# The first feed-forward's up product on h times gain, with the inverse root mean square applied afterwards in PSUM

## What was changed

`fnet` no longer makes `rstd`: it leaves the sum of squares in that tile and ends. `feed_forward` splits h times gain instead (hi on ScalarE, lo with one operation on VectorE), without 1/rms. The first up step loops over the feature blocks outermost and fills both blocks together, so that each feature block is used as it comes. On TensorE the sum over features goes ahead of it, and the two products that spread 1/rms come after the sixth feature block. Each up block is then multiplied by `rstd` in place in PSUM (`scale`, one VectorE operation of 128x1024 for each of the 44 blocks), and the taps wait for that. The adds into h change places among the VectorE operations of a step.

```diff
@@ fnet
-        acc = b.sb("acc", [P, S])
+        acc = rstd
...
-                mean_root(act, s["ss"], by_token, ps[:, 7, :], eps, s["root"])
-                act.wait_ge(s["ss"], 2)
-                act.copy(rstd[:, :].rearrange("p (a b) -> p a b", a=2), ps[:, 4:6, :]).then_inc(s["root"], 1)
...
-                inverse_by_token(dve, s["root"], by_token, idn, sq[0], s["diag"])
...
-                pe.wait_ge(s["acc"], KT - 1)
-                sum_by_token(pe, ps[:, 7, :], acc, ones, s["ss"])
-                pe.wait_ge(s["diag"], 1)
-                to_all(pe, ps[:, 4:6, :], ones, sq[0], s["ss"])
@@ feed_forward: scalar
-                        act.wait_ge(s_up, 2 * j + i + 1)
+                        act.wait_ge(s_scl, 2 * j + i + 1)
...
-                split_up(0, 0, True)
                 for k in range(KT):
-                    act.wait_ge(s_y, k + 1)
-                    act.copy(n_hi[:, k, :], y[k % 4][:, :]).then_inc(s_nhi, 1)
+                    if k < 2:
+                        act.copy(w_hi[0][k][:, :, :], w[k][:, :, :]).then_inc(s_whi, 1)
+                    act.activation(n_hi[:, k, :], h[:, k, :], ACT.Copy, scale=gain[:, k:k + 1]).then_inc(s_nhi, 1)
+                    if k == 2:
+                        act.wait_ge(s_mem, 2)
+                        mean_root(act, s_first, by_token, dn[0], eps, s_root)
+                for hf in range(2):
+                    act.wait_ge(s_first, 2)
+                    act.copy(rstd[:, hf * HALF:(hf + 1) * HALF], dn[1 + hf][:, :]).then_inc(s_root, 1)
                 split_up(1, 1, True)
@@ gpsimd
-                split_up(0, 0)
-                for k in range(1, KT, 2):
-                    pool.wait_ge(s_nhi, k + 1)
-                    pool.tensor_tensor(n_lo[:, k, :], y[k % 4][:, :], f32(n_hi[:, k, :]), ALU.subtract).then_inc(s_nlo[1], 1)
+                pool.wait_ge(s_whi, 2)
+                pool.wait_ge(s_wlo, 1)
+                pool.tensor_tensor(w_lo[0][1][:, :, :], w[1][:, :, :], f32(w_hi[0][1][:, :, :]), ALU.subtract).then_inc(s_wlo, 1)
@@ tensor
-                up_product(0, 0, True)
+                pe.wait_ge(s_mem, 1)
+                sum_by_token(pe, dn[0], rstd, ones, s_first)
+                for k in range(KT):
+                    pe.wait_ge(s_nlo, k + 1)
+                    for i in range(2):
+                        pe.wait_ge(s_wlo, i + 1)
+                        for hf in range(2):
+                            cc = slice(hf * HALF, (hf + 1) * HALF)
+                            mm = three_passes(pe, up[i][:, hf, :], w_hi[0][i][:, k, :], w_lo[0][i][:, k, :], n_hi[:, k, cc],
+                                              n_lo[:, k, cc], k == 0, k == KT - 1)
+                        if k == KT - 1:
+                            mm.then_inc(s_up, 1)
+                    if k == 5:
+                        pe.wait_ge(s_even, 1)
+                        for hf in range(2):
+                            mm = pe.matmul(dn[1 + hf][:, :], ones[:, :], diag[:, hf * HALF:(hf + 1) * HALF], start=True, stop=True)
+                        mm.then_inc(s_first, 1)
                 up_product(1, 1, False)
@@ vector
+                def scale(j, i):
+                    flat = up[i][:, :, :].rearrange("p a b -> p (a b)")
+                    dve.wait_ge(s_up, 2 * j + i + 1)
+                    if j == 0:
+                        dve.wait_ge(s_root, 4)
+                    dve.tensor_tensor(flat, flat, rstd[:, :], ALU.mult).then_inc(s_scl, 1)
...
+                dve.wait_ge(s_whi, 1)
+                dve.tensor_tensor(w_lo[0][0][:, :, :], w[0][:, :, :], f32(w_hi[0][0][:, :, :]), ALU.subtract).then_inc(s_wlo, 1)
                 for k in range(KT):
-                    dve.scalar_tensor_tensor(y[k % 4][:, :], h[:, k, :], gain[:, k:k + 1], rstd[:, :], ALU.mult,
-                                             ALU.mult).then_inc(s_y, 1)
-                    if k % 2:
-                        dve.wait_ge(s_nhi, k)
-                        dve.tensor_tensor(n_lo[:, k - 1, :], y[(k - 1) % 4][:, :], f32(n_hi[:, k - 1, :]),
-                                          ALU.subtract).then_inc(s_nlo[0], 1)
+                    dve.wait_ge(s_nhi, k + 1)
+                    dve.scalar_tensor_tensor(n_lo[:, k, :], h[:, k, :], gain[:, k:k + 1], f32(n_hi[:, k, :]), ALU.mult,
+                                             ALU.subtract).then_inc(s_nlo, 1)
+                    if k == 3:
+                        dve.wait_ge(s_mem, 4)
+                        inverse_by_token(dve, s_root, by_token, idn, diag, s_even)
                 for j in range(FT):
                     i, u = j // 2 - 1, j % 2
+                    scale(j, 0)
                     convolve(j, u, 0)
+                    scale(j, 1)
                     if i >= 0:
                         add(i, 8 * u)
+                        add(i, 8 * u + 1)
                     convolve(j, u, 1)
                     if i >= 0:
-                        add(i, 8 * u + 1)
                         add(i, 8 * u + 2)
+                        add(i, 8 * u + 3)
                     gate(j, u)
-                    for g in range(8 * u + 3, 8 * u + 8) if i >= 0 else ():
+                    for g in range(8 * u + 4, 8 * u + 8) if i >= 0 else ():
                         add(i, g)
```

More of the change, by code:

```diff
@@ L201, in fnet @@
         ny_hi, ny_lo = (b.sb(n, [P, NS, P], F32R) for n in ("ny_hi", "ny_lo"))
-        om = acc[0:1, 0:FOLD + P]
+        om = b.sb("om", [1, FOLD + P])
         om_hi, om_lo = (b.sb(n, [1, FOLD + P], F32R) for n in ("om_hi", "om_lo"))
@@ L208, in fnet @@
         comb = b.sb("comb", [P, KN], F32R)
-        ones, idn = b.sb("ones", [P, P]), b.sb("idn", [P, P])
-        by_token = b.sb("by_token", [P, S // P])
         ps = b.ps("ps", [P, 8, HALF])
@@ L214, in fnet @@
                  "a_lo", "grp", "p_hi", "p_lo", "wn_hi", "wn_lo", "wf", "w_hi", "w_lo", "pw", "qw", "pe_n", "h1", "h2", "sqh", "acc",
-                 "ss", "root", "diag")
+                 )
         s = {n: b.sem(f"s_{n}") for n in names}
@@ L219, in fnet @@
         s_res = [b.sem(f"s_res{u}") for u in range(2)]
-        M_STAT, M_FOLD, M_MID, M_ALL = 2, 4, 6, 9
+        M_STAT, M_FOLD, M_MID = 2, 4, 6
         def pairs(t, rows=slice(0, P)):
@@ L279, in _ @@
                 pool.memset(om[:, :], 0.0).then_inc(s["mem"], 1)
-                pool.memset(ones[:, :], 1.0).then_inc(s["mem"], 1)
-                identity(pool, idn, s["mem"], 7)
                 pool.wait_ge(s["chi"], 2)
@@ L627, in _ @@
                     mm.then_inc(s["pe_n"], 1)
-                pe.wait_ge(s["mem"], M_ALL)
-                pe.wait_ge(s["acc"], KT - 1)
-                sum_by_token(pe, ps[:, 7, :], acc, ones, s["ss"])
-                pe.wait_ge(s["diag"], 1)
-                to_all(pe, ps[:, 4:6, :], ones, sq[0], s["ss"])
 def feed_forward(nc, sems, name, h, rstd, gain, n_hi, n_lo, w, w_in, w_out, c, saved, ahead):
@@ L654, in feed_forward @@
         eps = b.sb("eps", [P, 1])
-        y = [t[0][0], t[1][0], t[0][1], t[1][1]]
         sq, acc, diag = [t[0][0], t[1][0]], t[0][1], t[1][1]
@@ L659, in feed_forward @@
         s_mem = b.sem("s_mem")
-        s_y = b.sem("s_y")
+        s_first = b.sem("s_first")
+        s_root = b.sem("s_root")
+        s_even = b.sem("s_even")
+        s_scl = b.sem("s_scl")
         s_nhi = b.sem("s_nhi")
-        s_nlo = [b.sem(f"s_nlo{i}") for i in range(2)]
+        s_nlo = b.sem("s_nlo")
         s_sq = b.sem("s_sq")
@@ L743, in commit @@
                         act.copy(wo_hi[u][:, :], wo[:, u, :]).then_inc(s_wohi, 1)
-                split_up(0, 0, True)
                 for k in range(KT):
-                    act.wait_ge(s_y, k + 1)
-                    act.copy(n_hi[:, k, :], y[k % 4][:, :]).then_inc(s_nhi, 1)
+                    if k < 2:
[7 more added lines that the diff above has]
+                    act.copy(rstd[:, hf * HALF:(hf + 1) * HALF], dn[1 + hf][:, :]).then_inc(s_root, 1)
                 split_up(1, 1, True)
-                for i in range(2):
-                    act.wait_ge(s_nlo[i], KT // 2)
                 taps(0, 0, True)
@@ L829, in up_product @@
                             for k in range(KT):
-                                if j == 0:
-                                    pe.wait_ge(s_nlo[k % 2], k // 2 + 1)
                                 mm = three_passes(pe, up[i][:, hf, :], w_hi[u][i][:, k, :], w_lo[u][i][:, k, :],
@@ L898, in gather @@
                     dve.tensor_tensor(acc[:, :], acc[:, :], sq[n % 2][:, :], ALU.add).then_inc(s_acc, 1)
+                dve.wait_ge(s_whi, 1)
+                dve.tensor_tensor(w_lo[0][0][:, :, :], w[0][:, :, :], f32(w_hi[0][0][:, :, :]), ALU.subtract).then_inc(s_wlo, 1)
                 for k in range(KT):
-                    if k >= 4:
-                        dve.wait_ge(s_nlo[k % 2], k // 2 - 1)
-                    dve.scalar_tensor_tensor(y[k % 4][:, :], h[:, k, :], gain[:, k:k + 1], rstd[:, :], ALU.mult,
-                                             ALU.mult).then_inc(s_y, 1)
```

(13 more changed lines are left out.)

## What the kernel has to compute

```python
def rms_norm(x, g):
    y = x * lax.rsqrt(jnp.mean(x * x, axis=-1, keepdims=True) + RMS_EPS)
    return y * g

def conv_ffn(h, w_in, conv_w, conv_b, w_out):
    u = h @ w_in                      # (1024, 1024) @ (1024, 5632)
    u = shift_prev(u) * conv_w[0] + u * conv_w[1] + shift_next(u) * conv_w[2] + conv_b
    gate, val = jnp.split(u, 2, axis=-1)
    return (jax.nn.silu(gate) * val) @ w_out      # (1024, 2816) @ (2816, 1024)

# layer 0: fourier_mixer, layer 1: rwkv7_mixer; after each of them
h = h + conv_ffn(rms_norm(h, norm_ffn_g[i]), ffn_w_in[i], ffn_conv_w[i], ffn_conv_b[i], ffn_w_out[i])
```

## Baseline

| | |
|---|---|
| time, median of 3 | 2132.82 us (2126.13 to 2183.01) |
| the profiled execution: its time | 2124.05 us |
| its span, slowest core | 2122.3 us (the other cores 2104.8 to 2117.1) |
| TensorE busy (share of the span) | 1745.2 us (82%) |
| VectorE busy | 1011.3 us (48%) |
| ScalarE busy | 653.9 us (31%) |
| GpSimd busy | 529.1 us (25%) |
| last square of h summed (end of `fnet`'s sums) | 160.8 us |
| first matmul of the up product | 177.45 us |
| first up step complete (last tap may start) | 219.33 us |
| 1/rms for the next layer begins (`feed_forward` ends) | 951.9 us |

### Profiler output for the unedited kernel

One profiled execution on the slowest core, in us unless ns is written; L12 is line 12 of the kernel. 1 busy time (PEld: TensorE's weight loads), 2 busy tenths in 40 slices (PEclk: granted clock), 3 DMA queues, 4 the chain that ended last, 5 costly groups with the idle time before them and its releaser, 6 DMA issues. The chain is left out here.

```text
span 2122.3 us, 30167 instructions; the slowest of 8 cores (2104.8 to 2122.3 us)
## 1 busy us (share of the span) xinstructions
PE 1745.2 (82%) x12797; PEld 1444.2 (68%) x12797; DVE 1011.3 (48%) x1397; ACT 653.9 (31%) x1051; POOL 529.1 (25%) x364
## 2 busy tenths in 40 slices
PE   2986999999999999987588926688888863588698
PEld 1874877888888887866476725466666753588697
DVE  6455142333423334267878631544555527743454
ACT  4222221221222212134444402344444443112243
POOL 2144223322133221202325451111111106300000
PEclk9896999999999999998799956577777875559899
DMA  5041102220122101232222071011111101212794
GB/s 179 21 131 60 39 21 60 60 58 16 46 60 60 50 16 54 61 80 80 69 70 58 31 253 70 10 23 26 30 23 24 37 11 35 45 23 68 233 303 158
DMA packets 193063, 146.04 MB, mean 69 GB/s; under 512 B 91823, under 2 KB 173871, under 8 KB 192930
## 3 DMA queue, kind: packets, MB, share of 16 engines
q1 hardware_dynamic: 187634, 126.42, 21.1%
q0 software_dynamic: 5296, 17.71, 2.5%
HBM read 124.10 MB, written 19.99 MB: 68 GB/s over the span
## 5 line engine op out<-in xcount | busy, mean ns | idle before, releaser
L108 PE MATMUL f_up<-l_x_hi,f_w_hi 128*128 128x512 f32 x704 | 282.6, 401 | 17.1 <-DVE l_x_lo L907 9.0
L109 PE MATMUL f_up<-l_x_lo,f_w_hi 128*128 128x512 f32 x704 | 281.3, 400 | 0.0
L110 PE MATMUL f_up<-l_x_hi,f_w_lo 128*128 128x512 f32 x704 | 281.0, 399 | 0.0
L876 DVE SCALAR_TENSOR_TENSOR f_t<-f_up,l_taps,f_t 128x1023 f32<-128x1023 f32 x44 | 56.3, 1279 | 369.6 <-ACT f_t L730 369.6
L893 DVE TENSOR_TENSOR l_h<-f_dn,l_h 128x512 f32<-128x512 f32 x176 | 116.3, 685 | 120.2 <-PE f_dn L110 119.4
L108 PEld LDWEIGHTS f_up<-l_x_hi,f_w_hi 128*128 128x128 f32 x704 | 133.7, 190 | 55.4 <-POOL l_x_lo L811 10.9
L110 PEld LDWEIGHTS f_up<-l_x_hi,f_w_lo 128*128 128x128 f32 x704 | 134.0, 190 | 32.7
L109 PEld LDWEIGHTS f_up<-l_x_lo,f_w_hi 128*128 128x128 f32 x704 | 134.0, 190 | 31.7
L792 POOL TENSOR_TENSOR f_w_lo<-l_ff_w,f_w_hi 128x1024 fp32r<-128x1024 f32 x44 | 112.7, 2583 | 154.0 <-ACT f_w_hi L722 154.0
L108 PE MATMUL f_dn<-f_a_hi,f_wo_hi 128*128 128x512 f32 x352 | 139.7, 397 | 12.5 <-DVE f_a_lo L926 6.8
L730 ACT ACTIVATE f_t<-f_up,l_taps 128x1024 f32<-128x1024 f32 x44 | 52.6, 1205 | 287.0 <-PE f_up L110 287.0
(11 more groups left out here) (553 smaller groups left out, 3654.8 us busy)
## 6 DMA issues: line engine op xcount, KB each, us to landing
l_ff_w<-ffn_in SPq DMA_DIRECT2D x44, 512.0 KB, 5.7
l_ff_w<-ffn_in SPq DMA_DIRECT2D x22, 1024.0 KB, 13.7
f_wo<-ffn_out SPq DMA_DIRECT2D x11, 1024.0 KB, 5.3
l_ff_wo<-ffn_out SPq DMA_DIRECT2D x11, 1024.0 KB, 15.1
l_mix_w<-w_rkv SPq DMA_DIRECT2D x16, 512.0 KB, 4.1
fn_x<-fnet_fold SPq DMA_DIRECT2D x8, 512.0 KB, 5.0
fn_xr<-x_feat SPq DMA_DIRECT2D x8, 512.0 KB, 3.7
scr_h<-l_h SPq DMA_DIRECT2D x8, 512.0 KB, 3.8
```

The costliest lines, as they stand in the source:

```text
L108: pe.matmul(out, whi, xhi, start=first, stop=False)
L109: pe.matmul(out, whi, xlo, start=False, stop=False)
L110: return pe.matmul(out, wlo, xhi, start=False, stop=last)
L876: dve.scalar_tensor_tensor(t[u][i][:, 1:S], flat[:, 0:S - 1], c[:, bass.ds(k, 1), 0], t[u][i][:, 1:S], ALU.mult, ALU.add).then_inc(s_conv, 1)
```

## Measured

Run time went down by 1.3%.

The kernel takes 2105.31 us (median of 4 runs, 2097.72 to 2124.82) against 2131.55 us before; the ratio is 0.9873, 95% interval 0.9825 to 0.992, so some 27 us less. Run again in a later series of runs it gave 0.9911, interval 0.988 to 0.9941, some 19 us less. The forecast was 2111 us.

What follows compares the result with a forecast made beforehand. It took the opening to be bound by 1/rms in series, with TensorE waiting or at half clock, and later stretches by TensorE. 25 us earlier, less 5.5 and perhaps 2 us: net about 18, from 2129 to 2111 us, range 2099 to 2122.

Steps and rivals of the forecast that it cites:

- the chain of small steps that makes 1/rms: Opening: 1/rms in series, squares summed at 160.8 us, `rstd` copied at 171.2, first up matmul at 177.45; no separate gain given.
- the feed: First up step: one ScalarE and one VectorE operation of 1.0 to 1.3 us feed twelve matmuls, so it no longer limits.
- estimated complete 33 us after the sums: First up step after the change: complete at about 194 us, 25 us earlier than the 219.3 us before.
- the first matmul: Start of the up product: TensorE sums over features first, 3.6 us, and can begin at about 166 us.
- 15 of 0.47 us: First up step's 96 matmuls: 15 slow at half clock and 81 fast at 0.235 us, 7 + 19 us.
- The price of finishing both blocks together: Before the second up step: a wait of about 5.5 us, and perhaps 2 us more if the clock falls.
- 5.5 us of waiting: Second up step waits for scale, tap and two convolutions, 1.3 + 1.2 + 2 x 1.3 us, with handovers about 5.5.
- The 44 scales: Steady state: about 57 us more VectorE work at 1.3 us each, hidden behind TensorE's work, so counted as nothing.
- its way to the other side: Scale ahead of the adds: TensorE waits 2.6 us in 22 steps, 57 us, about 2168 us; slower by over 2%: 0.03.

## Looking back

### Why the prediction was right, and which terms were off

The forecast was 2111 us, 18 us less, within 2%; measured were 2105.31 us (about 27 us less) and, repeated, about 19 us less. The place, the direction and the mechanism were right. **The main cause is the opening of the first feed-forward:** on core 0 its second up step completes 22.3 us earlier, counted from the last sum of squares (80.0 to 57.7 us), and on that core nothing is lost or gained after that: the stage ends 22.3 us earlier too. The 22.3 us are 28.0 us by which the first step completes earlier (57.6 to 29.6), less 5.7 us given back before the second step.

- **How the 22 us divide.** The forecast named first the chain of small steps that makes 1/rms, and the feed (the operations that make the product's hi and lo operands) in passing, and gave neither a share. By size the feed comes first. With the new feed kept but the chain put back in the path, the second step still completed 13.2 us earlier than before. With the chain deferred but the old feed and loop order, it completed 6.3 us earlier. Together 19.5, against 22.3 and, in the repeated run, 19.9 (80.0 less 60.1) for the whole change. The medians of cores 0 to 3 say the same: 13.6 and 6.0 of 20.7 us. So about two thirds come from feeding TensorE without gaps.
- **Why the old feed was slow.** Each feature block went through VectorE, ScalarE and then VectorE or GpSimd, and TensorE, which took only three matmuls of a block at first, idled between blocks and was granted 0.50. VectorE set the pace: it had hardly a pause and needed 5.6 us for two blocks, as long as TensorE took from one such pair to the next (179.83 to 185.46 us). Two of its products took 4.57 us beside one of GpSimd's subtracts, and 2.51 us when they were issued ahead of the first of these, so part of the price was waiting for GpSimd; no run separates that part. The new feed needs one operation on ScalarE and one on VectorE per block, 1.06 us (5.30 us for 5) and 1.22 us (4.87 us for 4).
- **The first up step was estimated complete 33 us after the sums; it was 29.6.** Two terms were too large: the first matmul came 4.0 us after the sums, not 5.2, and on core 0 only six matmuls ran slow, 2.7 us in all, where 15 of 0.47 us were assumed. The second is partly luck, for on core 1 about 13 ran slow (5.7 us), and its step was complete at 31.0.
- **The price of finishing both blocks together was forecast at 7.5 us; on core 0 it was 5.7, in the repeated run 6.7.** The second step's first block was complete 16.9 us after the first step's last matmul (183.98 to 200.88), where blocks otherwise follow every 11.2 us: 5.7 us, of which 3.89 us are idle and the rest is a clock of 0.87 after the gap. The forecast's 5.5 us of waiting (scale, tap, two convolutions) were the right operations, but they run from the first block's end, and TensorE still had 1.4 us of the second block's matmuls to do. Taking the first step block by block removed the idle time and completed the second step another 3.9 to 6.3 us earlier.
- **The 44 scales cost nothing that shows, as forecast, but for a reason that the forecast had not seen.** They keep VectorE busy for 54.1 us. Without 42 of them the kernel gained 22.3 us over the kernel before, no more than the change with all of them (19 and 27). But with the adds into h at their old places TensorE waited for them nine times between 280 and 880 us, 6.1 us on core 0 against 0.4. The prediction had this very mechanism as its way to the other side and priced it at 57 us; the new order of adds prevents it, and without that order it costs some 6 to 10 us of waits, and 8 to 11 us of time, not 57.

Both mis-sized terms, the first step's completion (3.6 us too late on core 0) and the price of finishing both blocks together (1.8 us too high), point the same way; they are most of the difference between the forecast 18 us and the 22.3 us of that core's stage.

Not settled: the two measurements of the whole change, 19 and 27 us, have overlapping intervals, and the stage is 19 to 22 us shorter (medians over the cores 19 and 21 us in the two profiles, core 0 of the first 22.3). What the rest of the larger one is was not looked for.

### What to carry to other kernels

A factor per column of a product's output can be applied after the product, so its chain of small steps need not stand ahead of the matmuls; but look also at how the operands are fed, since a dense start was worth twice as much here. When an operation is put into an in-order engine's loop, look at what stands behind it and frees a buffer: moving two adds ahead was what kept 44 new operations free. Filling two accumulators side by side makes both come free late; with a feed fast enough, one after the other was better here by 3.9 to 6.3 us.

### What the runs showed of the hardware

VectorE and GpSimd held each other up. With the old feed and a deferred root, VectorE's 128x1024 product for the inverse took 3.32 us, where it takes 1.23 alone; GpSimd had begun a subtract 0.12 us before it. VectorE's row, then GpSimd's:

```profile
174.77 3.32 DVE L147 TENSOR_TENSOR f_wo<-f_idn,f_by_token 128x1024 f32<-128x1024 f32 x1
...
174.65 2.36 POOL L810 TENSOR_TENSOR l_x_lo<-f_t,l_x_hi 128x1024 fp32r<-128x1024 f32 x1 [2.24 <-ACT l_x_hi L742]
```

It ended 1.08 us after GpSimd's 2.36 us were over, so it seems to have waited them out. The old feed of the kernel before shows both directions on core 0: of a pair of VectorE products the first began 0.10 us ahead of GpSimd's subtract, which then took 3.39 us (2.37 us once VectorE had stopped), and the second ended 1.08 us after the subtract. The pair took 4.57 us, where the pair issued ahead of GpSimd's first subtract took 2.51:

```profile
179.70 4.57 DVE L903 SCALAR_TENSOR_TENSOR f_t<-l_h,l_ff_gain,l_rstd 128x1024 f32<-128x1024 f32 x2
...
179.80 3.39 POOL L811 TENSOR_TENSOR l_x_lo<-f_t,l_x_hi 128x1024 fp32r<-128x1024 f32 x1 [2.24 <-ACT l_x_hi L748]
```

By the Trainium skill, page "SBUF — State Buffer", section "Who interferes with whom", the two share a pair of ports under an exclusive lock; these rows agree with it. The change leaves GpSimd one of the six subtracts that made the first step's operands.

In the change's profiled run TensorE of core 4 was granted 0.78 from 170 to 240 us and core 0's 0.98, with the same program:

```profile
170.00:240.00 70.00, 66.28 (x240) 53.65 (x239) 20.37 (x17) 16.86 (x17) 19.29 (x8) 0.78 0.07 17
...
170.00:240.00 70.00, 66.00 (x273) 52.00 (x271) 18.80 (x16) 19.17 (x20) 21.03 (x9) 0.98 0.16 46
```

All eight cores then had 1.00 from 300 to 880 us. The kernel's time is its slowest core's, and in that execution the slowest was core 5, beside it.
